# Index sums for eight items at a time in a sparse-attention block, and a later wait before the mask transposes

**Profile.** The page is one execution under the profiler, slowest core; times in us unless marked ns, Lnnn a source line. Parts: engine busy times, 40 slices in busy tenths (PEclk is TensorE's granted clock), DMA queues, the critical chain, the costliest instruction groups (busy, mean ns, idle before and its releaser), DMA issues.

```text
span 2871.6 us, 54388 instructions; the slowest of 8 cores (2866.0 to 2871.6 us)
## 1 busy us (share of the span) xinstructions
PE 2755.8 (96%) x18770; PEld 1434.7 (50%) x18770; DVE 1401.7 (49%) x2566; ACT 1165.7 (41%) x2082; POOL 165.2 (6%) x141
## 2 busy tenths in 40 slices
PE   4999999999999989999999999999999999999998
PEld 2554333333333448888888444444444444444443
DVE  3771477787695958888877322241111112102105
ACT  4771688777776137777788100021000000000002
POOL 1120000000000000000000000000000000000000
PEclk9999999999999999999999999999999999999999
DMA  8668256654545852323120989916836857572782
GB/s 204 186 163 150 45 101 111 115 115 97 109 76 105 160 123 46 76 47 76 32 76 9 180 146 174 194 49 84 95 50 82 87 74 93 59 92 46 85 111 117
DMA packets 297525, 289.90 MB, mean 101 GB/s; under 512 B 44848, under 2 KB 261936, under 8 KB 289968
## 3 DMA queue, kind: packets, MB, share of 16 engines
q0 software_dynamic: 215264, 147.43, 41.3%
q1 hardware_dynamic: 82000, 139.00, 15.7%
HBM read 383.49 MB, written 50.33 MB: 151 GB/s over the span
## 4 chain that ended last, share of the span: by engine, by line
PE 88%; DVE 6%; ACT 2%; issue 2%; DMA 1%; DVEq 0%; ACTq 0%; POOL 0%; SPq 0%; POOLq 0%
PE ps L106 50%; PE ps L610 11%; PE ps L739 4%; PE ps L561 4%; PE ps L727 4%; PE ps L709 4%; PE ps L607 4%; DVE arena L1127 3%; PE ps L624 3%; PE ps L644 2%; PE ps L538 1%; ACT arena L988 1%; DMA arena<-w_in 1%; ACT arena L941 1%; DVE arena L1168 1%
## 5 line engine op out<-in xcount | busy, mean ns | idle before, releaser
L106 PE MATMUL ps<-arena 128*128 128x512 bf16 (+1 forms) x8256 | 1502.2, 340 | 8.8 <-DVE arena L1309 4.6
L106 PEld LDWEIGHTS ps<-arena 128*128 128x128 bf16 x8256 | 732.7, 98 | 744.4 <-issue 18.2
L610 PE MATMUL ps<-arena 128*128 128x512 bf16 x2048 | 465.7, 380 | 0.8 <-ACT arena L919 0.7
L1127 DVE TENSOR_SCALAR_CACHE_REDUCE arena<-arena 128x512 bf16<-128x512 f32 (+7 forms) x160 | 418.0, 2613 | 19.8 <-DVE arena L1121 1.3
L941 ACT ACTIVATE arena<-ps,arena 128x512 bf16<-128x512 f32 x576 | 361.2, 695 | 143.9 <-PE ps L624 122.9
L988 ACT ACTIVATE arena<-ps 128x512 bf16<-128x512 f32 x576 | 339.7, 600 | 105.2 <-PE ps L727 79.5
L1018 ACT ACTIVATE arena<-ps 128x512 f32<-128x512 f32 x88 | 52.6, 598 | 795.8 <-PE ps L106 795.8
L1309 DVE TENSOR_TENSOR arena<-ps,arena 128x512 bf16<-128x512 f32 x88 | 60.9, 692 | 542.7 <-PE ps L106 542.7
L610 PEld LDWEIGHTS ps<-arena 128*128 128x128 bf16 x2048 | 190.8, 98 | 242.3 <-issue 33.4
L1234 DVE TENSOR_TENSOR arena<-arena 128x512 bf16<-128x512 bf16 x576 | 234.4, 420 | 64.6 <-ACT arena L988 46.0
L739 PE MATMUL ps<-arena 128*128 128x129 bf16 x2304 | 230.1, 222 | 10.9 <-DVE arena L1234 9.8
(11 more groups left out here) (139 smaller groups left out, 1631.0 us busy)
## 6 DMA issues: line engine op xcount, KB each, us to landing
arena<-w_in POOLq DMA_DIRECT2D x22, 2048.0 KB, 21.5
arena<-x_all SPq DMA_DIRECT2D x38, 1024.0 KB, 6.2
arena<-w_ff_gate POOLq DMA_DIRECT2D x22, 1024.0 KB, 15.6
arena<-w_ff_up POOLq DMA_DIRECT2D x22, 1024.0 KB, 20.1
arena<-w_ff_down POOLq DMA_DIRECT2D x12, 1536.0 KB, 22.7
g_s<-arena SPq DMA_DIRECT2D x64, 256.0 KB, 2.3
arena<-g_s SPq DMA_DIRECT2D x64, 256.0 KB, 8.3
v_s<-arena SPq DMA_DIRECT2D x32, 256.0 KB, 3.1
```

What stands on the lines that cost most here:

```text
L106: last = pe.matmul(out, lhsT=lhsT(kc), rhs=rhs(kc), start=kc == 0, stop=kc == n - 1)
L610: mm = pe.matmul(ps[6 + u % 2][:, :], lhsT=WF[u // 8 % 2][:, kc, c * 128:(c + 1) * 128], rhs=xnT[:, kc, th * 512:(th + 1) * 512], start=kc ...
L1127: dve.tensor_scalar(out=Mtm[:, 0:nk], in0=sc[:, 0:nk], scalar1=mid[:, c], scalar2=0.0, op0=ALU.is_gt, op1=ALU.add, accum_out=cnt[:, cc]).t ...
```

**Old kernel.**

- runs: 2872.61, 3070.35, 2871.43 us
- median: 2872.61 us
- profiled execution, slowest core (7): span 2871.6 us
- spans of the 8 cores: 2866.0 to 2871.6 us
- TensorE busy (matmuls): 2755.8 us, 96%
- VectorE busy: 1401.7 us, 49%
- ScalarE busy: 1165.7 us, 41%
- fill matmuls L610, L607: x2048, 465.7 us and x512, 119.7 us
- logits L624: x576, 95.4 us
- ReLU L941: x576, 361.2 us, 695 ns each

**Computes.**

```python
proj = xn @ w_in[l]
z_a, q, c_kv, q_idx, k_idx, w_idx, gates = jnp.split(proj, cuts, axis=-1)
...
logits = jnp.einsum("bthd,bsd->bths", qib, k_idx).astype(jnp.float32) * IDX_DIM ** -0.5
score = jnp.einsum("bth,bths->bts", wib.astype(jnp.float32) * IDX_HEADS ** -0.5, jax.nn.relu(logits))
score = jnp.where(adm[None], score, -jnp.inf)
_, sel = lax.top_k(score, k_sel)
```

**Patch.** The index sums are made for eight items in a row instead of four. The logits are made four at a time as before, with fill matmuls ahead of each four. The buffers for the ReLU's results grow from 8 to 12. The mask transposes first run their fill matmuls, eight more than before for i < 7, and only then wait for the mask and for the score copy. The number of matmuls of each kind stays the same.

```diff
@@ -156,7 +156,7 @@
     bounce = [V(112 * KB + s * 2 * KB, [512], F32) for s in range(4)]
     bounceb = [V(112 * KB + s * 2 * KB, [512], BF16) for s in range(4)]
     MT = V(120 * KB, [144, 128], BF16)
-    Rs = [V(88 * KB + s * KB, [512], BF16) for s in range(8)]
+    Rs = [V(a * KB, [512], BF16) for a in (88, 89, 90, 91, 92, 93, 94, 95, 157, 158, 159, 166)]
     sqv = V(156 * KB, [512], BF16)
     admb = V(160 * KB, [512], F32)
     Sm = [V(162 * KB + s * KB, [16, 32], BF16) for s in range(2)]
@@ -341,7 +341,7 @@
 
         if i == 7:
             return 16 * (NU - 4 + m)
-        return fill_mms(items_before(i + 2) - 1) + 6 * m
+        return fill_mms(items_before(i + 2) - 1) + 6 * m + 8
 
     def fill_dram(u):
         p, c, th = u // 8, u // 2 % 4, u % 2
@@ -628,27 +628,30 @@
             ni = 16 * (i + 1)
             logits_four(i, 0)
             pe.wait_ge(v_dm, i + 1)
-            for n in range(0, ni, 4):
+            for n in range(0, ni, 8):
                 fill(fill_mms(items_before(i) + n + 3))
-                if n + 4 < ni:
-                    logits_four(i, n + 4)
+                logits_four(i, n + 4)
+                fill(fill_mms(items_before(i) + n + 7))
+                if n + 8 < ni:
+                    logits_four(i, n + 8)
                 sg = n // 16
                 seg = segs_before(i) + sg
                 if n % 16 == 0 and seg >= 2:
                     pe.wait_ge(a_sc, seg - 1)
                 if n == 0 and i >= 2:
                     pe.wait_ge(a_mt, mt_first[i - 1])
-                for k in range(4):
+                for k in range(8):
                     N = items_before(i) + n + k
                     pe.wait_ge(a_R, N + 1)
-                    pe.matmul(ps[4 + seg % 2][32 * k:32 * k + 32, :], lhsT=Sm[i % 2][:, item(n + k)[2], :], rhs=Rs[N % 8],
-                              start=n % 16 == 0, stop=n % 16 == 12).then_inc(p_S, 1)
+                    pe.matmul(ps[4 + seg % 2][32 * (k % 4):32 * (k % 4) + 32, :], lhsT=Sm[i % 2][:, item(n + k)[2], :], rhs=Rs[N % 12],
+                              start=n % 16 == 0 and k < 4, stop=n % 16 == 8 and k >= 4).then_inc(p_S, 1)
 
         def mask_transposes(i):
-            pe.wait_ge(v_M, i + 1)
-            pe.wait_ge(a_sc, segs_before(min(i + 2, 8)))
             for m, (k0, nk) in enumerate(mt_groups(i), mt_first[i]):
                 fill(mask_fill(i, m - mt_first[i]))
+                if m == mt_first[i]:
+                    pe.wait_ge(v_M, i + 1)
+                    pe.wait_ge(a_sc, segs_before(min(i + 2, 8)))
                 if m >= 1:
                     pe.wait_ge(a_mt, m)
                 for k in range(nk):
@@ -936,9 +939,9 @@
                 sg, h = n // 16, n % 16
                 N = items_before(i) + n
                 act.wait_ge(p_L, N + 1)
-                if N >= 8:
-                    act.wait_ge(p_S, N - 7)
-                act.activation(out=Rs[N % 8], in_=ps[N % 4][:, :], func=AF.Relu, scale=absw[i % 2][:, item(n)[2]:item(n)[2] + 1]).then_inc(a_R, 1)
+                if N >= 12:
+                    act.wait_ge(p_S, N - 11)
+                act.activation(out=Rs[N % 12], in_=ps[N % 4][:, :], func=AF.Relu, scale=absw[i % 2][:, item(n)[2]:item(n)[2] + 1]).then_inc(a_R, 1)
                 if sg and h == 3:
                     score_copy(i, sg - 1)
                 if h % 4 == 0 and N:
```

**Outcome.** The edit cost 0.55% of the run time.

The changed kernel takes 2888.86 and 2886.76 us, against 2871.43 to 2874.54 us before: a ratio of 1.0055, 95% interval 1.0038 to 1.0071. It is slower by about 16 us, and the forecast was 2864 us.

What follows compares the result with a forecast made beforehand. TensorE was taken to bound the kernel until block 7's sums end at about 910 us, then VectorE's threshold search. Savings of 8 + 3 us less 2 us lost made 9 us, hence 2864 us, range 2857 to 2871.

Steps and rivals of the forecast that it cites:

- a saving of 8 us on the sums: TensorE's index sums: 72 runs fewer, each saving 0.11 us for a change of kind, about 8 us.
- 2 us lost to an uneven beat: Logits at uneven distances, 3.7 and 4.2 us instead of 3.9: TensorE waits a little for ScalarE, 2 us lost.
- eight sums in a run should need 0.55 us: TensorE's index sums, up to the next fill matmul: 0.33 + 0.22 us, where two runs of four needed 0.66.
- I count 3 us: Block boundaries: eight fills cover the masks' score-copy wait, could give 6 us; the wait returns at first boundaries, leaving 3 us.
- The strongest way to the other side: First 150 items and after boundaries: short distance stalls logits 0.3 us in each of 72 pairs, giving about 2884 us.
- The order of the chain: TensorE bounds until block 7's sums end, about 910 us; then VectorE's threshold search, so TensorE's savings move the end forward.

**Why the prediction was wrong.**

The forecast was 9 us faster, from a saving of 8 us on the sums, 3 us at the block boundaries, and 2 us lost to an uneven beat. Measured was a kernel slower by about 16 us (ratio 1.0055, 1.0038 to 1.0071), of which 14.0 us stand in the stage from the first logits to the last sum: 607.5 us before, 621.5 us after.

**The main cause: the waits between the sums.** Each index sum has a wait instruction of its own on TensorE, although the logits issued just ahead of the run had, in all but the last run of a block, already waited for the same ReLUs. Sums for different column groups run side by side, so four of them need the array for 0.22 us, 0.05 us each; but in many runs each sum starts 0.126 us after the one before it, with a wait of 51 ns and a weight load between them. A run of four often ends before this is felt: its fourth matmul still starts a median 0.44 us after its own wait instruction. In a run of eight that lead is used up: from the sixth sum on it is 0.11 us, the least seen anywhere. So a run took up to over 1.2 us instead of 0.55, 60.3 us over the 72 runs instead of 40. With one wait ahead of the eight sums and nothing else changed, the stage fell from 621.5 to 604.8 us. In the kernel before, one wait ahead of the four sums gave only 3.8 us. So with one wait to a run on both sides the change costs 1.1 us, and 12.9 of the 14.0 us go with the waits. Of the Trainium skill, the page "Perfetto Trace Analysis", section "Sequencer-only Instruction (DRAIN, etc)", has the sequencer ready for its next instruction only after such a one has waited and been executed; by that rule a wait of its own holds up the weight loads and matmuls behind it, and the trace agrees with its 0.126 us from sum to sum.

**The step "eight sums in a run should need 0.55 us" failed as a statement about the whole run.** It priced the change of kind and the array, and not the instructions. The price itself was right: with one wait ahead of each run and the mask transposes as before, 72 runs of eight took 45.8 us and 144 runs of four took 54.4 us, 8.6 us less where 8 had been computed. The page "TensorEngine Tiling (Array Packing)" of the Trainium skill, section "Key Properties", says that changing the tiling mode drains TensorE; the 0.11 us read at each change of kind fits that. Even so, the stage gained only 1.5 us by it, or 3.5 us at full clock, as fills and logits took most of the 8.6 us back. The 2 us set down for logits at uneven distances may have been too small by half, as about 4 us of that have no other name; this was not isolated.

**The step "I count 3 us" at the boundaries had the wrong sign.** The 1.0 us waits for the score copy did vanish. But the eight fill matmuls were then missing between the first two groups of logits of the next block, and TensorE stood still for part of the time while ScalarE made its ReLUs: busy for 1.66 us of 3. I had foreseen this pause at the first boundaries and set it at half of the gain of 6 us. With the later wait and the eight fills alone it took back all of the gain: the stage, less the half-clock time, was 0.8 us longer than before and not 3 us shorter. What I had left out is the clock. Behind such a pause the granted clock fell to 0.50, and thirteen fill matmuls took 4.53 us instead of 2.98. That kernel's stage was 5.9 us longer in all, with five stretches at 1.2 GHz on most cores instead of two. With sixteen fills ahead of the wait it was eight or nine stretches, and 11.8 us.

**The sum.** The sums for eight alone cost 8.8 us, the later wait with its eight fills alone 5.9 us, together 14.7 us against 14.0 measured. In the changed kernel four stretches at 1.2 GHz in place of two, on most cores, make 3.4 us of the 14.0; the stage at full clock grew by 10.5 us.

**The strongest way to the other side** was named as 2884 us by stalls of the logits at their short distance. The time came close to that by chance, as the mechanism was another: the logits did take longer (100.6 us on one core, against 89.4 before), but most of this came with the later wait and its eight fills alone (97.8), and with one wait for the eight sums they still took 101.0 us, and the loss was gone all the same. The order of the chain was read rightly: what TensorE lost before the last sum moved the search of the last threshold, which started at 925.65 us instead of 910.42 us on the slowest cores, and the kernel's end with it.

**What to carry to other kernels.**

Where several short matmuls run side by side, count the instructions of a run as well as its time in the array: one wait for the last producer, ahead of the run, instead of one for each matmul, gave 16.7 us here. Only with it did the longer run pay, by 1.5 us against the shorter one with the same single wait and the old order of the mask transposes. Before matmuls are moved ahead of a wait to fill it, look at which later pause they covered: a pause that grows can cost more through the clock behind it than by its own length, so compare the granted clock of the stretches behind it and not only the idle time.

**What the runs showed of the hardware that was not expected.**

- Two sets of four sums onto the same four column groups and the same bank follow one another in 0.216 us: with one wait, neighbouring sums start either within 0.02 us of each other or 0.20 to 0.22 us apart.
- A sum with a wait, a weight load and a matmul takes 0.126 us to be issued, more than twice its share of the array, 0.216 / 4 = 0.054 us.
- The clock fell behind pauses in which TensorE was still busy for about half of the time: 1.66 of 3 us, then 0.50; 1.44 of 3 us, then 0.54. But it did not fall behind every pause of that kind: with the later wait and its eight fills alone it fell at three or four of the six boundaries in the stage.
- The number of stretches at 1.2 GHz varies between cores of one execution (two to five with one wait in the changed kernel), and with it the stage, by about 1.6 us each. With one wait ahead of four sums in the kernel before, cores with one stretch took 601.6 us, with two 603.0 us, and with three 604.4 to 604.8 us: the whole spread is the clock's.
